# Two attentions whose first head is loaded during the projection before them, in a two-layer streaming encoder

**Profiler page.** The page is one execution under the profiler, slowest core; times in us unless marked ns, Lnnn a source line. Parts: engine busy times, 40 slices in busy tenths (PEclk is TensorE's granted clock), DMA queues, the critical chain, the costliest instruction groups (busy, mean ns, idle before and its releaser), DMA issues. The chain is left out here.

```text
span 3039.5 us, 48081 instructions
## 1 busy us (share of the span) xinstructions
PE 2877.7 (95%) x17652; PEld 2603.3 (86%) x17652; DVE 1696.9 (56%) x3238; ACT 1202.4 (40%) x2588; POOL 928.8 (31%) x1170
## 2 busy tenths in 40 slices
PE   8999889979899999999989997999798999999998
PEld 7777688968799999988878886888688999999886
DVE  3222178875756555457732211888666666555675
ACT  4222267752422232244433221777333222223443
POOL 1000088854344545400000000433344545442001
PEclk9999999989999999999999999999899999999999
DMA  4799587754565542265226885886532554325542
GB/s 151 169 224 243 149 282 239 253 161 126 181 195 173 168 137 72 83 223 174 83 82 190 256 207 154 296 268 212 151 115 72 170 177 149 101 66 170 188 129 108
DMA packets 479513, 512.43 MB, mean 169 GB/s; under 512 B 41216, under 2 KB 354592, under 8 KB 475056
## 3 DMA queue, kind: packets, MB, share of 16 engines
q1 hardware_dynamic: 479280, 509.36, 54.0%
HBM read 334.13 MB, written 188.87 MB: 172 GB/s over the span
## 5 line engine op out<-in xcount | busy, mean ns | idle before, releaser
L213 PE MATMUL ffn_bank<-ffn_x,ffn_w 128*128 128x320 f32 (+1 forms) x2464 | 734.9, 298 | 18.8 <-DVE ffn_p L2158 6.3
L214 PE MATMUL ffn_bank<-ffn_x,ffn_w 128*128 128x320 f32 (+1 forms) x2464 | 732.8, 297 | 0.0
L215 PE MATMUL ffn_bank<-ffn_x,ffn_w 128*128 128x320 f32 (+1 forms) x2464 | 732.8, 297 | 0.0
L213 PEld LDWEIGHTS ffn_bank<-ffn_x,ffn_w 128*128 128x128 f32 x2464 | 471.1, 191 | 21.4 <-issue 14.2
L214 PEld LDWEIGHTS ffn_bank<-ffn_x,ffn_w 128*128 128x128 f32 x2464 | 471.2, 191 | 0.1
L215 PEld LDWEIGHTS ffn_bank<-ffn_x,ffn_w 128*128 128x128 f32 x2464 | 471.0, 191 | 0.0
L213 PE MATMUL ffn_bank<-ffn_dw,ffn_dx 128*128 128x512 f32 x704 | 274.0, 389 | 2.5 <-DVE ffn_dx L2240 2.5
L214 PE MATMUL ffn_bank<-ffn_dw,ffn_dx 128*128 128x512 f32 x704 | 273.9, 389 | 0.0
L215 PE MATMUL ffn_bank<-ffn_dw,ffn_dx 128*128 128x512 f32 x704 | 273.9, 389 | 0.0
L1955 ACT ACTIVATE ffn_u<-ffn_u 128x256 f32<-128x256 f32 x88 | 39.2, 445 | 408.0 <-DVE ffn_u L2170 408.0
L1826 POOL TENSOR_TENSOR ffn_s<-ffn_s,ffn_p 128x256 f32<-128x256 f32 x88 | 87.0, 988 | 360.7 <-DVE ffn_p L2167 360.7
(11 more groups left out here) (278 smaller groups left out, 6463.8 us busy)
## 6 DMA issues: line engine op xcount, KB each, us to landing
ffn_raw<-in_w_gate_up SPq DMA_DIRECT2D x88, 512.0 KB, 5.9
ffn_tw<-in_w_down SPq DMA_DIRECT2D x88, 256.0 KB, 3.6
down_sums<-ffn_tw SPq DMA_DIRECT2D x88, 256.0 KB, 2.9
ffn_dr<-down_sums SPq DMA_DIRECT2D x88, 256.0 KB, 2.6
ffn_ar<-attn_turned SPq DMA_DIRECT2D x36, 512.0 KB, 5.2
fox_ks<-k_split SPq DMA_DIRECT2D x16, 1088.0 KB, 5.0
band_ks<-k_split SPq DMA_DIRECT2D x16, 1088.0 KB, 5.0
ffn_dr<-in_w_down SPq DMA_DIRECT2D x66, 256.0 KB, 2.8
```

The lines of the kernel that those rows point to most:

```text
L213: pe.matmul(out, xh, wh, start=first, stop=False, skip_group_check=joined)
L214: pe.matmul(out, xh, wl, start=False, stop=False, skip_group_check=joined)
L215: return pe.matmul(out, xl, wh, start=False, stop=last, skip_group_check=joined)
```

**Timings so far.**

- time, median of 3: 3046.35 us (3045.14 to 3047.56)
- profiled execution: 3041.21 us, span 3039.5 us
- mean granted TensorE clock: 0.979 of full
- PE busy: 2877.7 us, 95%
- weight loads (beside PE): 2603.3 us, 86%
- DVE / ACT / POOL busy: 1696.9 (56%) / 1202.4 (40%) / 928.8 us (31%)
- DMA: 512.43 MB, mean 169 GB/s

**Reference program.**

```python
for l in range(DEPTH):                                   # DEPTH = 2
    if l < N_A_LAYERS:                                   # layer 0: fox
        q, k, v, lf = fox_project(rms_norm(h, g_attn[l]), w_a_in[l], b_a_f[l])
        h = h + merge_heads(fox_attention_prompt(q, k, v, lf)) @ w_a_out[l]
    else:                                                # layer 1: band
        if j == 0:
            kb_p, vb_p = shared_kv(h, g_kv, w_kv)
        q = split_heads(rms_norm(h, g_attn[l]) @ w_b_q[j])
        h = h + merge_heads(band_attention_prompt(q, kb_p, vb_p, rel_bias[j])) @ w_b_out[j]
    h = h + swiglu(rms_norm(h, g_ffn[l]), w_gate_up[l], w_down[l])
# fox scores of a head: s = q k^T * scale + cq[:, None] - cum[None, :], causal, softmax, times v
# band scores: s = q k^T * scale + bias[clipped distance], own and 8 former chunks of 64 frames
# the streams do the same against caches of 128 keys; keys and values are outputs too
```

**Patch.** The first head's keys, queries and bias rows get buffers at fixed addresses that the projection does not use, and semaphores that outlive both phases. SyncE issues their loads after the fifth tile of the projection's last chunk, once the stores that they read from have landed. The store of the last value tile signals a semaphore of its own, and is no longer waited for at the projection's end but in the attention, by those who read those rows or write over that staging buffer. All buffers of the attention are laid out by hand so that what is written early lies clear of it. The attention starts with the loads of the values; GpSimd makes the mask of the streams' own keys later. The load of the output projection's second weight chunk waits for the last products with the values of head 14 instead of its scores. In the down projection, one semaphore counts two loads of hidden rows, and its readers wait for both. Cut to the core (the band's buffers, whose layout follows the same way, and the passing of the new argument are left out):

```diff
-            if turning:
-                kt = pw.ps("kt", [P, WC])
-                th = pw.sb("th", [P, NTS, WC])
-                tl = pw.sb("tl", [P, NTS, WC])
-                t_done, th_done, tl_done = pw.sem("t_done"), pw.sem("th_done"), pw.sem("tl_done")
-                t_stored = [pw.sem(f"t_stored{i}") for i in range(NTS)]
-            if "k" in kinds:
-                ct = pw.ps("ct", [P, WC])
-                craw = pw.sb("craw", [P, NCS, WC])
-                ch = pw.sb("ch", [P, NCS, WC])
-                cl = pw.sb("cl", [P, NCS, WC])
-                c_loaded = [pw.sem(f"c_loaded{i}") for i in range(NCS)]
-                c_done, ch_done, cl_done = pw.sem("c_done"), pw.sem("ch_done"), pw.sem("cl_done")
-                c_stored = [pw.sem(f"c_stored{i}") for i in range(NCS)]
+            kt = pw.ps("kt", [P, WC])
+            t_done, th_done, tl_done = pw.sem("t_done"), pw.sem("th_done"), pw.sem("tl_done")
+            t_stored = [pw.sem(f"t_stored{i}") for i in range(NTS)]
+            ct = pw.ps("ct", [P, WC])
+            c_loaded = [pw.sem(f"c_loaded{i}") for i in range(NCS)]
+            c_done, ch_done, cl_done = pw.sem("c_done"), pw.sem("ch_done"), pw.sem("cl_done")
+            c_stored = [pw.sem(f"c_stored{i}") for i in range(NCS)]
...
+                    totals = {k: [sum(dmas_of(x)[k][i] for x in kinds) for i in range(len(v))]
+                              for k, v in dmas_of("").items()}
+
+                    def heads_stored():
+
+                        for i in range(NTS):
+                            sp.wait_ge(t_stored[i], 16 * totals["turned"][i])
+                        for i in range(NCS):
+                            sp.wait_ge(c_stored[i], 16 * totals["cached"][i])
+                        if gates:
+                            gates.all_stored(sp)
...
+                                where = ahead.last_stored if (n, t) == (chunks - 1, NT - 1) else stored[t % NS]
                                 for dst, s in stage_stores(kind, i, t, stage[:, t % NS, :]):
-                                    sp.dma_start(dst, s).then_inc(stored[t % NS], 16)
+                                    sp.dma_start(dst, s).then_inc(where, 16)
...
+                            if (n, t) == (chunks - 1, 4):
+                                heads_stored()
+                                ahead.load(sp)
                     if pending:
                         turns += 1
                         store_turned(*pending, turns)
-                    if gates:
-                        gates.all_stored(sp)
-                    totals = {k: [sum(dmas_of(x)[k][i] for x in kinds) for i in range(len(v))]
-                              for k, v in dmas_of("").items()}
-
+                    totals["stage"][(NT - 1) % NS] -= len(stage_stores(kinds[-1], 0, NT - 1, None))
                     for i in range(NS):
                         if totals["stage"][i]:
                             sp.wait_ge(stored[i], 16 * totals["stage"][i])
-                    if turning:
-                        for i in range(NTS):
-                            sp.wait_ge(t_stored[i], 16 * totals["turned"][i])
-                    if "k" in kinds:
-                        for i in range(NCS):
-                            sp.wait_ge(c_stored[i], 16 * totals["cached"][i])
...
+class FirstHead:
+
+
+
+
+    AT = SPACE_AT + 122880
+
+    def __init__(self, nc, name, sem, ks_d, qh_d, ql_d, stores, negcum=None, toep=None):
+        at = [self.AT]
+
+        def take(what, shape, dt=F32):
+            place = at[0]
+            at[0] += 4 * math.prod(shape[1:])
+            return nc.alloc_sbuf_tensor_at(f"{name}_{what}", shape, dt, offset=place)
+
+        self.sources, self.negcum, self.toep, self.stores = (ks_d, qh_d, ql_d), negcum, toep, 16 * stores
+        self.ks, self.q2 = take("ks0", [P, KT * P], F32R), take("q20", [P, 2, TOK], F32R)
+        if negcum is not None:
+            self.ncb, self.ncs = take("ncb0", [P, QT * P]), take("ncs0", [P, 2 * P])
+        else:
+            self.toe, self.toes = take("toe0", [P, TOEP - P]), take("toes0", [P, CACHED + NEW])
+        self.end = at[0]
+        self.kq_in, self.b_in, self.last_stored = sem(f"{name}_kq_in"), sem(f"{name}_b_in"), sem(f"{name}_last_stored")
+
+    def load(self, sp):
+        ks_d, qh_d, ql_d = self.sources
+        sp.dma_start(f32(self.ks[:]), ks_d[0]).then_inc(self.kq_in, 16)
+        sp.dma_start(f32(self.q2[:, 0, :]), qh_d[0]).then_inc(self.kq_in, 16)
+        sp.dma_start(f32(self.q2[:, 1, :]), ql_d[0]).then_inc(self.kq_in, 16)
+        if self.negcum is not None:
+            load_sums(sp, self.negcum, 0, self.ncb, self.ncs, self.b_in)
+        else:
+            sp.dma_start(self.toe[:], self.toep[0][0]).then_inc(self.b_in, 16)
+            sp.dma_start(self.toes[:], self.toep[1][0]).then_inc(self.b_in, 16)
+
+
+def load_sums(sp, negcum, hd, ncb, ncs, loaded):
+
+    sp.dma_start(ncb[:], negcum[hd:hd + 1, 0:QT * P].to_broadcast([P, QT * P])).then_inc(loaded, 16)
+    for x in range(STREAMS):
+        at = QT * P + x * P
+        sp.dma_start(ncs[x * NEW:(x + 1) * NEW, 0:P], negcum[hd:hd + 1, at:at + P].to_broadcast([NEW, P])
+                     ).then_inc(loaded, 16)
+    sp.dma_start(ncs[:, P:], negcum[hd:hd + 1, (KT - 1) * P:].to_broadcast([P, P])).then_inc(loaded, 16)
...
+        ph.sb("space", [P, SPACE - KC * WC])
+        mneg = ph.sb("mneg", [P, PB])
+        at = [SPACE_AT + 4 * KC * WC]
...
+        vraw = take("vraw", [P, KT, P])
+        vs = [take(f"vs{i}", [P, KT, P], F32R) for i in range(2)]
+        ks = [first.ks, take("ks1", [P, KT * P], F32R)]
+        q2 = [first.q2, take("q21", [P, 2, TOK], F32R)]
...
+            ncb = [first.ncb, take("ncb1", [P, QT * P])]
+            ncs = [first.ncs, take("ncs1", [P, 2 * P])]
...
+        assert at[0] <= FirstHead.AT
+        at[0] = first.end
+
+
+        if fox:
+            bias = take("bias", [P, 2, wide + narrow])
+            bsm = [take(f"bsm{i}", [P, 2 * P]) for i in range(2)]
+            own = take("own", [P, P])
+            pr = take("pr", [P, PB // 2, wide + narrow])
...
                 def load_values(p, piece):
+                    if p == PAIRS // 2:
+                        sp.wait_ge(first.last_stored, first.stores)
...
-                load_head(0)
                 for piece in range(VP):
                     load_values(0, piece)
                 load_head(1)
...
-                        sp.wait_ge(qk_done, UH * (HEADS - 1))
+                        sp.wait_ge(pv_done, values_through(HEADS - 2))
...
-                    pool.wait_ge(b_loaded[hd % 2], 16 * (STREAMS + 2) * (hd // 2 + 1))
+                    if hd:
+                        pool.wait_ge(b_loaded[hd % 2], 16 * (STREAMS + 2) * ((hd + 1) // 2))
+                    else:
+                        pool.wait_ge(first.b_in, 16 * (STREAMS + 2))
...
+                        if n == 2:
+                            streams_mask()
...
-                        band_streams(hd)
                         band_edges(hd)
+                        if hd:
+                            band_streams(hd)
...
                         for piece in range(VP):
                             split_values(hd, piece)
+                        if hd == 0:
+                            streams_mask()
+                            band_streams(hd)
...
+                    if n == PB // 2:
+                        dve.wait_ge(first.last_stored, first.stores)
...
-                        pe.wait_ge(kq_loaded[b], 48 * (hd // 2 + 1))
+                        if hd:
+                            pe.wait_ge(kq_loaded[b], 48 * ((hd + 1) // 2))
+                        else:
+                            pe.wait_ge(first.kq_in, 48)
...
-        hy_in = [ph.sem(f"hy_in{i}") for i in range(FT)]
+        hy_in = [ph.sem(f"hy_in{i}") for i in range(FC)]
...
-                    sp.dma_start(hidden_part(f, 1)[:, 0:WC], hid_d[f, :, 1, 0:WC]).then_inc(hy_in[f], 16)
+                    sp.dma_start(hidden_part(f, 1)[:, 0:WC], hid_d[f, :, 1, 0:WC]).then_inc(hy_in[f // 2], 16)
...
-                    dve.wait_ge(hy_in[c], 16)
+                    dve.wait_ge(hy_in[c // 2], 32)
```

More of the change, by code:

```diff
@@ L11 @@
 from contextlib import ExitStack
+import math
 import concourse.bass as bass
@@ L226, in dense_block @@
                 stage_stores=None, turned_stores=None, cached=None, cached_stores=None, x_in=None, load_x=None,
-                gains_loaded=None, gate=None):
+                gains_loaded=None, gate=None, ahead=None):
     chunks = len(kinds)
@@ L261, in chunks_of @@
             before = {k: [b + per[k][x] for x, b in enumerate(v)] for k, v in before.items()}
-    turning = "q" in kinds or "k" in kinds
     with Phase(nc, name) as ph:
@@ L270, in dense_block @@
             wl = pw.sb("l", [P, KC, WC], F32R)
+            th = pw.sb("th", [P, NTS, WC])
+            tl = pw.sb("tl", [P, NTS, WC])
+            craw = pw.sb("craw", [P, NCS, WC])
+            ch = pw.sb("ch", [P, NCS, WC])
```

(70 more changed lines are left out.)

**After the run.** The kernel now needs 0.66% less time.

The changed kernel takes 3025.55 us (median of 4 runs, 3022.70 to 3030.53) against 3046.61 us: a ratio of 0.9934, 95% interval 0.9923 to 0.9946. That is 21.1 us less, by the interval 16.5 to 23.5. The profiled execution took 3022.70 us, its span is 3021.0 us. Beside the same kernel before on another occasion it took 3027.87 us against 3047.55 (0.9939, 0.9927 to 0.9951).

What follows compares the result with a forecast made beforehand. It took TensorE as busy 95% of the span, standing still at both attentions' starts. Fox about 12 us less plus band about 11.5 made 23.5 less, 3022.9; predicted 3023 us, range 3017 to 3031.

Steps and rivals of the forecast that it cites:

- 12 us at the fox attention: Fox attention: TensorE's gap before the first score shrinks from 12.3 to about 1.8 us; about 12 us less in all.
- 11.5 us at the band attention: Band attention's start: the 14.3 us wait, less 1.8, less 1, gives about 11.5 us less.
- head 0's loads no longer stand between the barrier and the first score: Start of both attentions: head 0 in place before the barrier, removing most of TensorE's waits of 12.3 and 14.3 us.
- 1.8 were forecast: Before the fox attention's first score: TensorE's gap shrinks from 12.3 to about 1.8 us.
- The store was the small part: Projection's end, fox: with the store out of the wait, about 2.2 of 3.43 us between eviction and start go.
- the 1 us that was to be lost behind it: Band attention: 1 us subtracted from its gain, besides the 1.8 us also subtracted from the 14.3.
- The lead: Fox attention's start: GpSimd's diagonal mask, which the first maximum needs, comes 13.8 us earlier.
- about 1.5 us, an estimate: Fox attention's start: about 1.5 us given back because GpSimd reaches its first value split before the values land.
- The way to the other side: Down projection: paired hidden-row waits expose 2.8 us for each of 11 pairs in two blocks, 61.6 us, 3084.5; given little chance.

**Why the prediction was close, and which of its terms was mis-sized.**

The forecast was 3023 us, 23.5 us less, as the sum of 12 us at the fox attention and 11.5 us at the band attention. Measured are 3025.55 us, 21.1 us less (16.5 to 23.5), and 19.7 us less on another occasion. In the traces the two attentions account for 19.3 us. An attention is measured here from the projection's last eviction to the store of head 12's result; the kernel before has one trace.

- **The main cause is what the prediction named: head 0's loads no longer stand between the barrier and the first score.** With those loads alone moved back to the attention's start, everything else changed, the kernel took 3046.62 us, 1.0006 (0.9997 to 1.0016) of the kernel before. TensorE's gap before the first score was 12.3 (fox) and 14.3 us (band) before the change, 2.3 and 3.1 us after it (1.8 were forecast), and 10.6 and 13.4 us with the loads moved back.
- **The store was the small part, as forecast.** About 2.2 us of the 3.43 between eviction and start were to go; 1.8 went (1.62 are left). With the store waited for again TensorE's gaps were 4.0 and 6.2 us instead of 2.3 and 3.1, and the kernel took 3026.71 us, still 17 us below the one before.
- **The band attention: forecast 11.5 less, measured 11.5** (216.76 to 205.29 us), and 10.3 in a second trace. That the first fits to the tenth is partly luck: the gap shrank by 11.2 instead of 12.5, and the 1 us that was to be lost behind it was not. There GpSimd makes the mask of the streams' own keys behind the value splits of head 0, and the first trace has one stretch of 3.4 us at 1.2 GHz behind the start, where fox has two of 6.8.
- **The fox attention is where the sum was off: forecast 12 less, measured 7.8 and 6.4 in two traces.** The lead was sized well (13.8 forecast, 13.4 measured at GpSimd's diagonal mask). The mis-sized term is what it gave back of that lead, "about 1.5 us, an estimate", for values that land late: that wait measured 0.72 us, but 5.5 us were lost in all. What the estimate left out is the mask of the streams' own keys, which the change moves from GpSimd's idle time into its chain of first biases, 2.04 us; VectorE's maxima, and through them TensorE, wait for that chain. With the mask made during the projection the fox attention took 4.2 to 4.3 us less in two pairs of traces, 12.1 and 10.7 below the kernel before, and the whole kernel 3022.46 us against 3027.87 on the same chip.
- **About half of those 4 us is the granted clock.** After the waits for biases TensorE worked from 384.6 to 391.4 us at 1.2 GHz with no gap. The lead over the kernel before, taken at VectorE's maxima, fell there from 10.4 us (seventh maximum) to 7.9 (ninth). With 21 matmuls of unread result put into TensorE's gaps, and the mask left where it was, one stretch of 3.4 us at 1.2 GHz was left of two of 6.8, the lead stayed at 10.4, and the fox attention was 2.5 us shorter. With the mask made during the projection that stretch did not occur either, and the lead stayed at 12.2 from the third maximum to the ninth (12.4 in a second trace). The Trainium skill, "TensorE: Matmul & The Clock Gate", under its terms, takes the penalty as the time at the reduced clock times one minus the ratio; for the 6.8 us at half rate that is an estimate of 3.4 us, where the lead lost 2.6.
- **The way to the other side, that the paired waits for hidden rows in the down projection would cost 61.6 us, did not occur.** The changed kernel was 8.05 us ahead at the first matmul of the first FFN and 7.62 at the first of the next projection, behind that FFN's pairs; in the second FFN the lead went from 18.44 to 18.78 us.

What stays open is when the lower clock falls in the FFN behind the fox attention, and that hides much of such a gain in a single trace. Against the kernel before, the FFN lost 0.4 to 0.5 us in the two traces that, like it, spend 27 us at 1.2 GHz from the attention's end to 900 us, and 2.6 to 6.5 us in the five traces with 31 to 41 us.

**What to carry to other kernels.**

When a load that everything waited for is taken away, list what the other engines did during that wait; it was free, and it may land on the path that becomes the new start (here 2 us of GpSimd work that cost 4). Price a shortened gap at the first instruction and again one stage later: 13.4 us of lead at the first mask were 7.8 us at the store of head 12's result, and all that was lost went in the first 27 us. Loads that open a phase can be issued in the one before where there is room that it does not use; here the time shows no gain beside that one.

**What the runs showed of the hardware.**

TensorE's granted clock did not fall only at the long stop. In the kernel before, one stretch of 20.5 us at 1.2 GHz (372.55 to 393.03 us) began 5.2 us into the stop of 12.3 us, and TensorE worked for only 8.4 us of it. In the changed kernel, with no stop over 2.73 us at the attention's start, there were two shorter stretches (6.8 us each), with 4.2 us of work in the first and no gap in the second. So the shorter waits came with less time at half rate, 13.7 us, but more of it under work, 11.0 us. Filling 21 matmuls into the gaps made the stage faster although their results are never read: 232.42 against 234.95 and 236.36 us.
